# A hybrid decoder step: the sample's front beside prompt tile 0, its decode attention in slots 6 to 14, its late stages with prompt tile 3

**Trace summary.** One profiled execution on the slowest core, in us unless ns is written; L12 is line 12 of the kernel. 1 busy time (PEld: TensorE's weight loads), 2 busy tenths in 40 slices (PEclk: granted clock), 3 DMA queues, 4 the chain that ended last, 5 costly groups with the idle time before them and its releaser, 6 DMA issues.

```text
span 2612.8 us, 31489 instructions
## 1 busy us (share of the span) xinstructions
PE 1798.1 (69%) x10486; PEld 867.7 (33%) x10486; DVE 1260.5 (48%) x3211; ACT 498.4 (19%) x1057; POOL 1285.1 (49%) x1172
## 2 busy tenths in 40 slices
PE   5989699999967755795656666666665632456637
PEld 2444344443425222232233344334433310112212
DVE  1115675435366756435435345354453566644561
ACT  2112222102222010211122222222222100001211
POOL 0005365335447655534564444355353477746773
PEclk8999899999988966897877768777776766687768
DMA  6679879889979998999999999999999999999996
GB/s 218 235 270 350 310 274 361 322 318 366 384 264 318 395 358 314 341 365 375 367 339 387 400 383 389 374 399 393 399 381 340 399 380 400 403 337 407 354 375 241
DMA packets 338178, 913.48 MB, mean 350 GB/s; under 512 B 36865, under 2 KB 46242, under 8 KB 337378
## 3 DMA queue, kind: packets, MB, share of 16 engines
q0 software_dynamic: 160512, 580.99, 58.7%
q1 hardware_dynamic: 138386, 257.46, 27.5%
q10 hardware_dynamic: 39120, 73.02, 7.7%
HBM read 894.82 MB, written 16.52 MB: 349 GB/s over the span
## 4 chain that ended last, share of the span: by engine, by line
DMA 29%; PE 22%; POOL 7%; issue 4%; SPq 4%; DVE 3%; ACT 1%; ACTq 1%; POOLq 0%; DVEq 0%
DMA arena<-in_cache_k_dram 14%; POOL arena L2286 7%; DMA arena<-in_peer_v_dram,arena 4%; PE ps L478 4%; PE ps L810 4%; PE ps L2275 4%; DMA arena<-in_w_in_dram 3%; PE ps L821 2%; SPq L1318 2%; PE ps L1136 2%; DMA arena<-in_peer_w_q_dram 2%; PE ps L881 2%; SPq L1319 1%; DMA arena<-in_w_out_dram 1%; DMA out_ret_sample_dram<-arena 1%
## 5 line engine op out<-in xcount | busy, mean ns | idle before, releaser
L2286 POOL DMA_INDIRECT arena<-in_peer_u_dram,arena x544 | 583.6, 1073 | 723.4 <-PE ps L2275 549.4
L2286 POOL DMA_INDIRECT arena<-in_peer_v_dram,arena x544 | 660.2, 1214 | 382.9 <-DVE arena L2190 222.7
L2190 DVE CUSTOM_DVE_ANT_0 arena<-arena 128x1024 f32<-128x1024 f32 x544 | 644.2, 1222 | 229.1 <-DMA arena<-in_peer_u_dram,arena 211.8
L478 PE MATMUL ps<-arena 128*128 128x512 f32 (+1 forms) x1472 | 689.9, 623 | 86.9 <-DMA arena<-in_w_in_dram 27.5
L2275 PE MATMUL ps<-arena 128*32 128x512 f32 x2176 | 323.9, 709 | 212.3 <-DMA arena<-in_peer_v_dram,arena 212.3
L478 PEld LDWEIGHTS ps<-arena 128*128 128x128 f32 (+1 forms) x1472 | 278.2, 195 | 472.9 <-issue 368.7
L810 PE MATMUL ps<-arena 128*128 128x128 f32 x1024 | 190.3, 346 | 278.2 <-DMA arena<-in_cache_k_dram 246.0
L810 PEld LDWEIGHTS ps<-arena 128*128 128x128 f32 x1024 | 149.7, 177 | 360.4 <-DMA arena<-in_cache_k_dram 273.8
L2275 PEld LDWEIGHTS ps<-arena 128*32 128x32 f32 x2176 | 73.0, 123 | 387.1 <-issue 384.9
L1332 ACT ACTIVATE arena<-ps 128x512 f32<-128x512 f32 x256 | 141.3, 593 | 231.6 <-PE ps L810 206.3
L2283 POOL DMA_DIRECT2D arena<-h_for_experts x80 | 41.1, 529 | 197.0 <-DMA h_for_experts<-arena 196.9
(11 more groups left out here) (221 smaller groups left out, 1641.2 us busy)
## 6 DMA issues: line engine op xcount, KB each, us to landing
arena<-in_w_in_dram SPq DMA_DIRECT2D x156, 512.0 KB, 8.0
arena<-in_cache_k_dram SPq DMA_DIRECT2D x256, 256.0 KB
arena<-in_cache_v_dram ACTq DMA_DIRECT2D x256, 256.0 KB
arena<-in_peer_w_q_dram SPq DMA_DIRECT2D x64, 512.0 KB, 13.2
arena<-in_w_out_dram SPq DMA_DIRECT2D x32, 512.0 KB, 9.9
arena<-in_w_b_up_dram SPq DMA_DIRECT2D x24, 512.0 KB, 6.9
arena<-h_for_experts POOLq DMA_DIRECT2D x80, 128.0 KB, 10.6
arena<-in_peer_u_dram,arena POOLq DMA_INDIRECT x544, 11.8
```

The costliest lines, as they stand in the source:

```text
L478: last = pe.matmul(bank[0:rows(t), :], x[:, c, cs], weight(pe, g.no, name, c), start=(c == 0), stop=(c == nd - 1))
L2190: dve.tensor_tensor_reduce(ring[j], ring[j], HREP[:, g, :], 1.0, 0.0, ALU.mult, ALU.add, A16[:, p, 4 * g + a:4 * g + a + 1]).then_inc(u_us ...
L2286: pool.indirect_dma_start(ring[j], None, table, bass.IndirectOffsetOnAxis(ap=IDX[:, i % 3, 4 * g + a:4 * g + a + 1], axis=0)).then_inc(row ...
```

**Old kernel.**

| | before |
|---|---|
| median of three runs | 2612.19 us (2606.53 to 2613.48) |
| profiled execution, span | 2612.8 us |
| TensorE busy | 1798.1 us (69%) |
| VectorE busy | 1260.5 us (48%) |
| GpSimd busy | 1285.1 us (49%) |
| ScalarE busy | 498.4 us (19%) |
| DMA | 913.48 MB, mean 350 GB/s |
| queue of the gathers, share of 16 DMA engines | 580.99 MB, 58.7% |
| hardware queues, share | 257.46 MB, 27.5% and 73.02 MB, 7.7% |

**Task.**

```python
h = rms_norm(x, norm_mix_g)
qa, ka, va, qb, kb, vb, gb, ga_pre, gb_pre = split(h @ w_in)      # w_in: 1024 x 6656
# branch a: stick-breaking attention, over the prompt, or over cache + own rows for the sample
z = q @ k.T * HD ** -0.5 + bias
a = where(mask, exp(log_sigmoid(z) + suffix_sum(log_sigmoid(-z))), 0)
o_a = a @ v
# branch b: retention by chunks with a state of 4 heads x 128 x 256 (sample: one per sequence)
o_b = (q @ k.T * decay) @ v + q @ state * q_decay
state = exp(C * lg) * state + (k * k_decay).T @ v
# merge and output
merged = sigmoid(ga_pre) * (o_a @ w_a_up) + sigmoid(gb_pre) * ((rms_norm(o_b) * silu(gb)) @ w_b_up)
x = x + merged @ w_out
# experts: 8 heads, 16 of 128 x 128 experts for each token and head
h2 = rms_norm(x, norm_ffn_g)
s = (h2 @ w_q) @ sub_keys
e, g = top 16 of the sums of the two halves' top 16
x = x + sum_k g * gelu(peer_u[e] . h2) * peer_v[e]
# gate
y = x + sigmoid(rms_norm(x) @ w_ple_gate) * (p @ w_ple)
```

**Modification.** The groups become tile 0 with the sample, tiles 1 and 2, and tile 3. The sample's front (N to M without branch a) runs before slot 0, with its retention states; its queries, keys and values are kept in DRAM. Decode attention becomes a stream of its own in slots 6 to 14.1. The sample's branch a of the merge, its output and its expert scores run with tile 3 in slots 14.2 to 21.9, and the fourth group with its own pass over weights is gone. The norm of tiles 1 and 2, which before ran while tile 0 was in stage K, is placed at slot 0.05. Memory areas are laid out anew, the marks of TensorE's finished stages become the last filled bank of each stage, and the waits are changed to match. The diff is cut to its core:

```diff
 HEADS_AT_ONCE = {0: 4, 1: 4, 2: 2, 3: 2}
 GROUPS = []
-for items_, late_ in (([0], [0]), ([1, 2], [1, 2]), ([3, PT], [3]), ([], [PT])):
+for items_, late_ in (([0, PT], [0]), ([1, 2], [1, 2]), ([3], [3, PT])):
     GROUPS.append(Group(len(GROUPS), items_, late_, list(GROUPS)))
-WITH_SAMPLE, LAST = 2, 3
+FIRST, SECOND, THIRD = GROUPS
...
+STAGES = [(g_.no, s) for g_ in GROUPS for s in "NQARTGMOK"]
 STAGE_NO = {s: k for k, s in enumerate(STAGES)}
+PERIODS = 2 * DECB
+DECODE_UNITS = 4 * PERIODS
+DECODE_SPAN = (6.0, 14.1)
+DEC_AT = KV_AT + 3 * D
...
+STAGE_LENGTH = {0: dict(N=10, Q=35, A=25, R=45, T=65, G=30, M=65, O=30, K=55),
+                1: dict(N=8, Q=33, A=70, R=47, T=22, G=26, M=74, O=31, K=61),
+                2: dict(N=6, Q=20, A=60, R=30, T=20, G=18, M=60, O=35, K=55)}
+SPANS = {0: (-2.0, -1.0), 1: (0.05, 5.95), 2: (14.2, 21.9)}
...
+    out["decode"] = (lo, (hi - lo) / (DECODE_UNITS + 12))
...
+def decode_when(unit):
+    lo, one = STAGE_TIMES["decode"]
+    return lo + one * unit
+
+
 class Background:
 
 
-    def __init__(self, stages):
-        self.stages = stages
-        self.due = next(stages, None)
+    def __init__(self, *streams):
+        self.streams = [[next(s, None), s] for s in streams]
 
     def until(self, s):
-        while self.due is not None and self.due <= s:
-            self.due = next(self.stages, None)
+        while True:
+            due = [x for x in self.streams if x[0] is not None and x[0] <= s]
+            if not due:
+                return
+            first = min(due, key=lambda x: x[0])
+            first[0] = next(first[1], None)
...
+    qd = nc.dram_tensor("sample_queries_keys", (P, 2 * P), F32, kind="Internal").ap()
+    vd = nc.dram_tensor("sample_values", (NS, 512), F32, kind="Internal").ap()
...
-        def block_order(g):
-            return W_ORDER if g.n else [n for n in W_ORDER if n[:2] in ("au", "wo", "wq")]
         def pieces(name):
             return 2 if name[:2] == "au" else 4
-        W_PIECES = [(g.no, n, k) for g in GROUPS for n in block_order(g) for k in range(pieces(n))]
+        W_PIECES = [(g.no, n, k) for g in GROUPS for n in W_ORDER for k in range(pieces(n))]
...
-        def act_norm(act, g, begin):
+        def act_norm(act, g):
 
             q, a = g.no, AREA[g.no]
             if q == 0:
                 act.wait_ge(ident_in, 32)
             for i, t in enumerate(g.items):
-                yield begin + 1e-6 * i
+                yield when(q, "N", 0.9 * i)
+                if q == 1 and i == 0:
+                    past(act, "pe", 0, "K")
+                if q == 2 and i == 0:
+                    act.wait_ge(o_kept, 2 * DECB)
...
-                if (q, name) == (0, "K"):
-                    yield from act_norm(act, GROUPS[1], when(0, "K", 0.1))
-                if name != "N":
-                    yield from stages[name](act, GROUPS[q])
-                elif q != 1:
-                    yield from act_norm(act, GROUPS[q], when(q, "N", 0))
+                yield from stages[name](act, GROUPS[q])
...
+                g, a = FIRST, AREA[0]
+                load_state(0)
+                load_state(1)
+                load_weights(sp, 0, "gb1", 0)
+                drained(0, "Q", "pe", "act")
+                sp.dma_start(qd, mem(RING_AT + 15 * D, 2 * P)).then_inc(qs_stored, 16)
+                sp.dma_start(vd, a["Vs"][0:NS, :]).then_inc(qs_stored, 16)
+                states()
+                load_weights(sp, 0, "bu0", 0)
+                for k in range(2):
+                    sp.wait_ge(state_out[k], 16 * (DECB // 2))
+                drained(0, "G", "pe", "act", "dve")
+                load_late_x(g)
+                load_gain(g)
+                load_weights(sp, 0, "wo0")
+                pr = plan[0, "M"]
+                sp.wait_ge(m_product, product_no(g, 3, PT))
+                sp.dma_start(md[0], a["M"][1][0:NS, :]).then_inc(ms_stored, 16)
+                wait_free(sp, pr.use[4, PT], pr.use[6, PT])
+                sp.dma_start(md[1], a["SGA"][0:NS, :]).then_inc(ms_stored, 16)
+                load_weights(sp, 0, "wo1", 0)
+                drained(0, "M", "pe", "dve")
+                sp.wait_ge(ms_stored, 32)
+                load_keys(g)
+                load_weights(sp, 0, "wq0")
+                store_late(g)
+                load_weights(sp, 0, "wq2")
+                store_keys(g)
+                load_weights(sp, 0, "wq3")
+                drained(0, "K", "pe", "act")
+                sp.wait_ge(kd_stored, 16)
+                sp.wait_ge(xd_stored, 16 * FIRST.ln)
+                sp.wait_ge(h2_stored, 16 * FIRST.ln)
+                g = SECOND
+                load_x(g)
+                load_weights(sp, 1, "gb0", 0)
+                drained(1, "R", "pe", "act", "dve")
+                load_late_x(g)
+                load_weights(sp, 1, "wo1", 0)
+                drained(1, "M", "pe", "act", "dve")
+                load_gain(g)
+                load_keys(g)
+                load_weights(sp, 1, "wq0")
+                store_late(g)
+                load_weights(sp, 1, "wq3")
+                drained(1, "K", "pe", "act")
+                sp.wait_ge(xd_stored, 16 * SECOND.ln)
+                sp.wait_ge(h2_stored, 16 * SECOND.ln)
+                sp.wait_ge(qs_stored, 32)
+                sp.dma_start(table[0:1, :], ins["page_table"].rearrange("b n -> (b n)").rearrange("(a n) -> a n", a=1)).then_inc(table_in, 16)
+                sp.dma_start(QTs.rearrange("p a n -> p (a n)"), qd[:, 0:P]).then_inc(qs_in, 16)
+                sp.dma_start(KTs.rearrange("p a n -> p (a n)"), qd[:, P:2 * P]).then_inc(qs_in, 16)
+                sp.dma_start(Vs[0:NS, :], vd).then_inc(qs_in, 16)
+                sp.wait_ge(table_in, 16)
                 load_cache()
-                drained(LAST, "D", "pe", "act", "dve")
-                sp.dma_start(AREA[LAST]["M"][0:NS, 0, :], md[0]).then_inc(ms_in, 16)
-                sp.dma_start(AREA[LAST]["SGA"][0:NS, :], md[1]).then_inc(ms_in, 16)
-                load_weights(sp, LAST, "au1", 0)
+                g, a = THIRD, AREA[2]
+                load_x(g)
+                load_weights(sp, 2, "gb0", 0)
+                drained(2, "R", "pe", "act", "dve")
+                sp.wait_ge(v_stored, 16 * TILES)
+                load_late_x(g)
+                sp.dma_start(a["M"][1][0:NS, :], md[0]).then_inc(ms_in, 16)
+                sp.dma_start(a["SGA"][0:NS, :], md[1]).then_inc(ms_in, 16)
+                load_weights(sp, 2, "gb1", 0)
+                sp.wait_ge(t_state, RH * PT)
+                sp.dma_start(outs["ret_prompt"][0, 0].rearrange("h d e -> d h e"), ST).then_inc(ret_stored, 16)
+                load_weights(sp, 2, "wo1", 0)
+                drained(2, "M", "pe", "act", "dve")
                 load_gain(g)
-                load_late_x(g)
                 load_keys(g)
-                load_weights(sp, LAST, "wq0")
+                load_weights(sp, 2, "wq0")
                 store_late(g)
-                load_weights(sp, LAST, "wq3")
-                drained(LAST, "K", "pe", "act", "dve")
+                load_weights(sp, 2, "wq3")
+                drained(2, "K", "pe", "act", "dve")
...
+                pool.wait_ge(h2_stored, 16 * FIRST.ln)
+                wait_full(pool, plan[0, "K"][0][3])
                 for g in range(4):
                     load_h_rows(pool, 0, g)
                 pool.wait_ge(idx_put, 2)
+                pool.wait_ge(v_stored, 16 * FIRST.n)
+                pool.wait_ge(qs_stored, 32)
```

More of the change, by code:

```diff
@@ L216, with stage_units @@
[L216 to L223, removed]
+def stage_units(g, s):
+    k, e, p = len(g.tiles), len(g.late), g.sample
+    return {"N": g.n + 1, "Q": 3 * (k + p) + 4, "A": g.steps + 4, "R": 4 * (k + p) + 4, "T": RH * k + (4 + 4 * DECB) * p + 3,
+            "G": 2 * (k + p) + 4, "M": 8 * k + (6 if p else 2) + 3, "O": 2 * e + 5, "K": 4 * e + 4}[s]
@@ L231, in stage_times @@
         at = 0.0
[L232 to L235, removed]
+        for s, length in STAGE_LENGTH[g.no].items():
+            out[g.no, s] = (lo + (hi - lo) * at / total, (hi - lo) * length / total / stage_units(g, s))
+            at += length
     for t in GATE_ORDER:
@@ L306, in bass_decoder_step @@
         tot = small(4)
-        nothing = small(2, len(STAGES))
+        nothing = small(2, len(STAGES) + 1)
+        oaTs = small(HP, NS)
         top = [SMALL_AT, XB_AT]
@@ L403, in wait_free @@
         def wait_free(eng, *uses):
-            for b in range(5):
+            for b in range(8):
                 k = max([u[1] + 1 for u in uses if u[0] == b], default=0)
@@ new lines, in __init__ @@
+                self.order = []
+                for c in range(len(names) + 1):
+                    if c < len(names):
+                        self.order += [(c, t) for t in tiles]
+                    if c - 1 in sampled:
+                        self.order.append((c - 1, PT))
+                for n, (c, t) in enumerate(self.order):
+                    self.use[c, t] = take_next(g, kind)
```

(132 more changed lines are left out.)

532 lines of the change are left out of this document (199 added, 333 removed).

**After the run.** The kernel now needs 5.4% more time.

The changed kernel takes 2749.84 us (median of five runs, 2742.64 to 2770.55) against 2609.5 us for the kernel before (median of five runs as well): 1.0535 times the kernel before, 95% interval 1.0489 to 1.0581. The forecast was 2625 us, in a range of 2565 to 2685. The profiled execution after has a span of 2767.5 us. It is the slowest of the five, 21 us above their median, so the parts read from its trace add up to more than the 140 us between the medians.

What follows compares the result with a forecast made beforehand. From tile 0's experts to the end, transfers were taken to bound the kernel. 2612 us plus 105 (front) plus 25 (norm) minus 64 (fewer bytes) minus 53 (faster stretch) gave 2625 us, between 2565 and 2685.

Steps and rivals of the forecast that it cites:

- The longer front: Sample's front before the first expert, where nothing hides it: part and state products plus state round trips, together about 105 us.
- 64 us down to products: In the front, the sample's part products and state products on TensorE, 37.1 and 26.6 us.
- 45 us to the state transfers' round trips: In the front, three further rounds of state store and load with two buffers, at half the crowded 29 us.
- The way to the other side: Longer beginning costs only 70 us, sample's products filling TensorE's 43 idle us, norm's delay hidden: about 2565 us.
- The delayed norm: Second group's norm, reached by ScalarE only after slot 0's dot products: 25 us of idle TensorE.
- The 117 us of gains: Behind the front: 64 us from fewer bytes in the saturated part and 53 us from a faster 700 to 1270 us stretch.
- 64 us for 24 MB less: Saturated part: second weight loading and a turned-key load removed, retention states moved ahead; at 379 GB/s, 64 us saved.
- 53 us for the stretch with the sample's front: Stretch 700 to 1270 us: 196 MB at 379 GB/s instead of 344 take 517 us, not 570.
- decode in fewer slots moves the same bytes at the same rate and gives nothing by itself: Decode attention planned over fewer slots: same bytes, same rate, no gain of its own.

**Why the prediction was wrong.**

The main cause of the 140 us: the change moves the sample's front to where no expert work runs beside it, which costs 97 us, delays the next group, whose stretch takes 54 us more, and takes in return 21 MB out of the rest, which pays nothing, because decode attention with 8 slots beside it instead of 11 runs at a pace of its own and leaves the DMA engines partly idle (share 0.92 instead of 1.02). These parts are read from the profiled executions, which lie 155 us apart.

**The longer front: right in size, wrong in make-up.** The forecast took 105 us for it, and the first group ended 96.6 us later (239.4 to 336.0 us). I had put 64 us down to products and 45 us to the state transfers' round trips, which make 109 us and not 105. In the trace the products are 37.1 + 30.2 us, near the forecast, and the sums of parts and the products with the old states, left out of the sum, add 15.7 + 8.6 us; the wait for states is 11.5 us. Stores and loads that stood on the chain with 19 and 10 us, where they competed with the gathers, took 2.9 and 3.8 us (medians) in the quiet front, so the 45 us were far too much. That the total came out near is luck: one term too large made up for two that were missing. The way to the other side that I had named, the sample's products filling TensorE's 43 idle us in the front, didn't happen: its idle time there rose to 57 us. With six of the eight states left out the front ended 39 us earlier and the kernel took 42 us less, so what that run took from the front was paid in full.

**The delayed norm: right in kind, too small.** The forecast took 25 us of idle TensorE for the norm of tiles 1 and 2, which no longer runs ahead of slot 0. TensorE stood idle for 31.36 us before its first product for these tiles, and the group's whole stretch took 54 us more (478.6 to 532.6). With the norm put back into tile 0's last stage, and the load of its input with it, the group ended 41 us earlier and the kernel took 2712 us instead of 2750. The other 15 us of the stretch are not explained.

**The 117 us of gains: this step failed.** The forecast divided the bytes behind the second group by 379 GB/s, the rate that the kernel before had reached in its decode: 64 us for 24 MB less, 53 us for the stretch with the sample's front. The rest took 1898.9 us instead of 1894.8. The bytes did fall, by 21 MB, but the rate fell with them, from 365 to 353 GB/s. The step that said "decode in fewer slots moves the same bytes at the same rate and gives nothing by itself" was the wrong one. Decode ran at 382 GB/s before because 11 slots of gathers ran beside it and filled what it left over. With 8 slots beside it, the stretch ran at 339 GB/s: its 264 MB took 778 us, where 379 GB/s would have taken 697. These 81 us are most of the 121 us that are missing (117 forecast gain and 4 loss). The stretch of tile 3 with the sample's late stages, 510.3 us at 366 GB/s instead of 379, gives another 17 us. For that stretch the 53 us were right in kind: without the sample's front its rate did rise, from 344 to 366 GB/s. Where the remaining 20 us or so went is open.

The runs show that this is a pace and not a limit of the transfers. With decode planned so that 4, 8 and 11 slots ran beside it, it took 673, 778 and 844 us at DMA shares of 0.83, 0.92 and 1.01; the kernel before, with 11 slots, took 842 us. That is some 24 us for a slot beside decode, against about 44 us for each of six slots that ran alone, so each slot taken away from decode loses about 20 us, and the change took away three. Put back beside 11 slots, decode made the kernel 38 us faster than the changed one, at 2711.5 us. Reading the page numbers before the wait for a free key buffer, with no byte less and no slot moved, took 42 us off decode and 31 us off the changed kernel; the same edit took 6 us off the kernel before, which is within its noise (ratio 0.9957 to 1.0004); there decode was already at the transfers' rate. In the changed kernel TensorE was busy for 479 of decode's 778 us and waited 250 us for key pages, and while it waited VectorE and GpSimd stood behind it in their own order: GpSimd's wait for VectorE's dot products rose from 91.6 to 173.3 us. With 11 slots beside decode in the new place it was back at 88.5 us. The Trainium skill says in "Perfetto Trace Analysis", section "Optimization Strategy", that kernels with several regimes may gain by interleaving them, and that the same gap repeated on the engine that should be saturated can mean too few buffers. The trace agrees with the first: the front alone used 0.62 of the DMA engines, and the 39 us taken from it came off the total in full. To the second it has the same wait of TensorE for key pages, which come through two buffers, 48 times in decode; whether more buffers would end it, no run shows. The Trainium skill's page "PSUM — Partial Sum Buffer", section "Engine vs sequencer instructions", calls the queues of ScalarE and VectorE strictly first in, first out. The trace agrees: on ScalarE the norm came only behind slot 0's gelu, which itself waited 20.56 us.

What the runs leave open: how much of decode's own pace is TensorE's work and how much the steps between TensorE, ScalarE and VectorE. No run took TensorE's work away alone, and none had a third key buffer. Nor did a run put the early norm, the earlier page numbers and the 11 slots together (38, 31 and 38 us one by one), so whether the new order can beat the kernel before is not shown.

**What to carry to other kernels.**

A rate read from a stretch belongs to the mix of work in that stretch: before dividing bytes by it, ask whether what remains after the change still fills the transfers, by looking at the largest waits inside the stretch. Count what runs beside a stage by its bytes or gathers. A stage whose loop has a pace of its own should run beside as much independent work as it can hide, and work moved ahead of the first slot, with nothing beside it, adds its full length to the total. Removed bytes pay only where the transfers are what ends last.

**What the runs showed of the hardware.**

**TensorE's clock fell while it worked on small products.** From 126 to 176 us in the changed kernel it was granted 0.50, the 1.2 GHz level, although the engine was busy for 19.08 of 24 and 19.24 of 26 us, with state products of 32 rows and short waits for states:

```profile
105.00:126.00 21.00, 17.48 (x83) 8.32 (x81) 4.87 (x16) 7.43 (x24) 0.00 (x0) 1.00 0.60 210
126.00:150.00 24.00, 19.08 (x64) 10.74 (x64) 9.71 (x23) 0.00 (x0) 0.00 (x0) 0.50 0.41 126
150.00:176.00 26.00, 19.24 (x65) 10.91 (x65) 7.05 (x18) 0.00 (x0) 0.00 (x0) 0.50 0.46 147
...
200.00:270.00 70.00, 67.61 (x232) 25.48 (x232) 6.83 (x15) 9.74 (x17) 0.00 (x0) 1.00 0.65 229
```

With the dense weight products it was back at 1.00, the 2.4 GHz level. In the kernel before the same products ran at both levels: of the eight groups of eight products, one for each state, six took 3.78 us and two took 1.99 us, as here:

```profile
985.92 1.99 PE L990 MATMUL ps<-arena 32*128 32x256 f32 x8
```

In the changed kernel all eight took 3.77 or 3.78 us, which is why the state products grew from 26.6 to 30.2 us. At 1.99 us each they would have taken some 14 us less, an estimate from these rows, in a front where nothing hides them.

**The same transfers were two to four times as fast in the quiet front.** A load of a 512 KB state landed after 3.8 us (median) and a store after 2.9 us, against 6.8 and 11.3 us in the kernel before, where the gathers ran beside them.
